# The last two products of an encoder layer: each weight load takes the raw buffer set that comes free first

### Which function is being tuned?

```python
h = rms_norm(x, norm_g)
u = h @ w_in                      # 4096 x 10240: q, k, v and a gate z
o = attention(q, k, v)            # 32 query heads of 128, 8 key/value heads, |t-s| <= 128
x = x + (o * silu(z)) @ w_out     # 4096 x 4096
gate = sigmoid(rms_norm(x, ple_norm_g) @ w_gate)   # 4096 x 4096
return x + (p @ w_proj) * gate    # p is 256 wide
```

### Which lines change?

`turn` goes. For each load, in list order, the set is taken whose second slot is free at the lowest count of `lo_done` (the first of them where two are equal). At the start of each product set 4 is marked as free from the first unit of the ninth quad on. SP's wait for the conversions that read the upper part of `stage` now stands before every use of set 4 in a pair 0.

```diff
     raw_free = [G_OUT * HALVES - RING + s + 1 for s in range(RING)] + [0, 0]
     raw_count = [G_OUT * HALVES // RING] * RING + [0, 0]
-    turn = [0, 2]
     for k, q in enumerate(loads):
-        if (q.pair, k % QUADS) == (0, 9):
-            turn.insert(0, 4)
-        elif (q.stage, q.pair, k % QUADS) == (GATE, 0, 0):
-            turn.remove(4)
-        q.raw = turn.pop(0)
-        turn.append(q.raw)
+        if (q.pair, k % QUADS) == (0, 0):
+            raw_free[RING:] = [table[q.stage][0][8].unit + 1] * 2
+        q.raw = min((0, 2, RING), key=lambda r: raw_free[r + 1])
         q.raw_free = tuple(raw_free[q.raw + h] for h in range(2))
         for h in range(2):
             raw_free[q.raw + h] = q.unit + h + 1
...
                 w = w_out if q.stage == OUT else w_gate
-                if q.raw == RING and q.raw_free[0] == 0 or (q.stage, q.pair) == (GATE, 0) and q.raw == RING:
+                if q.pair == 0 and q.raw == RING:
                     sp.wait_ge(conv_lo, QUADS * (q.stage + 1))
```

### Where does the old version spend its time?

The page is one execution under the profiler, slowest core; times in us unless marked ns, Lnnn a source line. Parts: engine busy times, 40 slices in busy tenths (PEclk is TensorE's granted clock), DMA queues, the critical chain, the costliest instruction groups (busy, mean ns, idle before and its releaser), DMA issues.

```text
span 1743.2 us, 20717 instructions
## 1 busy us (share of the span) xinstructions
PE 1670.9 (96%) x7498; PEld 1360.3 (78%) x7498; DVE 1203.2 (69%) x1369; ACT 884.4 (51%) x1135; POOL 29.0 (2%) x27
## 2 busy tenths in 40 slices
PE   7999999999999999999999999999999899998997
PEld 6888888888888888888888867877777777676675
DVE  7654465665656575666657778887877787877787
ACT  8443445454545545454546555554655545544453
POOL 1000000000000000000000000000000000000000
PEclk9999999999999999999999999999999999999999
DMA  8666665656565655556565557565655564656454
GB/s 291 196 190 194 193 180 169 180 163 191 153 192 167 180 169 172 178 168 180 163 196 165 191 173 241 193 242 171 220 189 193 193 214 152 229 174 212 172 175 169
DMA packets 137741, 328.32 MB, mean 188 GB/s; under 512 B 10576, under 2 KB 14928, under 8 KB 137680
## 3 DMA queue, kind: packets, MB, share of 16 engines
q1 hardware_dynamic: 136688, 327.20, 59.4%
q10 hardware_dynamic: 992, 0.31, 0.1%
HBM read 319.08 MB, written 8.39 MB: 188 GB/s over the span
## 4 chain that ended last, share of the span: by engine, by line
PE 62%; DVE 19%; DMA 12%; ACT 4%; issue 2%; ACTq 0%; SPq 0%; DVEq 0%
PE bank L1354 17%; PE bank L1356 17%; PE bank L1355 17%; DVE w_lo L1072 6%; DMA raw<-in_w_out_dram 4%; DMA raw<-in_w_gate_dram 4%; ACT w_hi L602 3%; PE bank L1510 2%; DVE PT_lo L1072 2%; PE bank L1512 2%; PE bank L1513 2%; DMA stage<-in_w_out_dram 2%; DVE arena L1158 2%; DMA stage<-in_w_gate_dram 2%; DVE qT_lo L1072 2%
## 5 line engine op out<-in xcount | busy, mean ns | idle before, releaser
L847 DVE TENSOR_TENSOR w_lo<-raw,w_hi 128x1024 fp32r<-128x1024 f32 x320 | 391.2, 1223 | 315.4 <-ACT w_hi L509 314.2
L509 ACT ACTIVATE w_hi<-raw 128x1024 fp32r<-128x1024 f32 x320 | 339.2, 1060 | 391.1 <-PE bank L1356 388.3
L1354 PE MATMUL bank<-w_lo,aT_hi 128*128 128x512 f32 x1280 | 502.8, 393 | 8.8 <-DVE w_lo L847 8.8
L1356 PE MATMUL bank<-w_hi,aT_lo 128*128 128x512 f32 x1280 | 499.5, 390 | 0.0
L1355 PE MATMUL bank<-w_hi,aT_hi 128*128 128x512 f32 x1280 | 499.3, 390 | 0.0
L1510 PE MATMUL bank<-w_lo,aT_hi 128*128 128x512 f32 x676 | 272.7, 403 | 49.1 <-DVE w_lo L1072 34.0
L1354 PEld LDWEIGHTS bank<-w_lo,aT_hi 128*128 128x128 f32 x1280 | 241.1, 188 | 57.2 <-issue 8.7
L1356 PEld LDWEIGHTS bank<-w_hi,aT_lo 128*128 128x128 f32 x1280 | 240.9, 188 | 50.8
L1355 PEld LDWEIGHTS bank<-w_hi,aT_hi 128*128 128x128 f32 x1280 | 241.2, 188 | 48.6
L1512 PE MATMUL bank<-w_hi,aT_hi 128*128 128x512 f32 x676 | 264.7, 392 | 0.0
L1513 PE MATMUL bank<-w_hi,aT_lo 128*128 128x512 f32 x676 | 264.1, 391 | 0.0
(11 more groups left out here) (203 smaller groups left out, 1670.7 us busy)
## 6 DMA issues: line engine op xcount, KB each, us to landing
raw<-in_w_in_dram SPq DMA_DIRECT2D x320, 512.0 KB, 3.6
raw<-in_w_out_dram SPq DMA_DIRECT2D x90, 512.0 KB, 6.0
raw<-in_w_gate_dram SPq DMA_DIRECT2D x90, 512.0 KB, 6.6
stage<-in_w_out_dram SPq DMA_DIRECT2D x38, 512.0 KB, 6.4
stage<-in_w_gate_dram SPq DMA_DIRECT2D x38, 512.0 KB, 6.6
out_dram<-arena SPq DMA_DIRECT2D x7, 1024.0 KB, 8.1
stage<-in_xT_dram SPq DMA_DIRECT2D x8, 512.0 KB, 8.4
arena<-in_x_dram SPq DMA_DIRECT2D x4, 1024.0 KB, 10.0
```

Of the source, the lines that this page charges most:

```text
L509: nc.scalar.activation(w_hi[:, i % RING, :], raw[:, i % RING, :], ACT.Copy).then_inc(hi_done, 1)
L847: nc.vector.tensor_tensor(w_lo[:, i % RING, :], raw[:, i % RING, :], w_hi[:, i % RING, :].bitcast(F32), ALU.subtract).then_inc(lo_done, 1)
L1354: nc.tensor.matmul(outs[t][:, :], ahi, wlo, start=first and jj == 0, stop=False)
L1356: last = nc.tensor.matmul(outs[t][:, :], alo, whi, start=False, stop=final and jj == 1)
```

### How long did it take before?

| | us |
|---|---|
| median of three runs | 1744.48 (1742.1 to 1747.62) |
| profiled execution, its own time | 1744.97 |
| its span, first to last instruction | 1743.2 |
| OUT product, matmuls of its pairs 0 to 3 | 959.0 to 1326.9 |
| GATE product, matmuls of its pairs 0 to 3 | 1326.9 to 1734.4 |

### Did it help?

Change in run time: -3.6%.

The changed kernel takes 1683.18 us (median of four runs, 1682.71 to 1683.6), the kernel before 1745.86 in the same comparison (1742.1 to 1747.62). The ratio is 0.9644, with a 95% interval of 0.9626 to 0.9661: 62 us less, 3.6%. The span went from 1743.2 to 1681.3 us. The forecast was 1687.

The account below looks back on a forecast made before the run. PE lost 90.5 us, its rounds held by a 12.1 us circle of load, copy and DVE work against its own 10.2. Rounds 47.5 plus boundaries 10.5 make 58: 1744.5 - 58 = 1686.5, said as 1687; range 1676 to 1703.

Parts of the forecast that it names:

- The rounds: Regular rounds of the last two products: 49.5 of PE's 90.5 us loss lies there and should go nearly whole.
- The circle: A round in OUT: dense landing 6.7, ACT's copy 1.1, DVE's work 4.3, together 12.1 us against PE's 10.2.
- The late loads at the tenth quads: Tenth quad of pair 0: loads that now wait longer cost nothing to 3.5 us a product; 1 taken for each.
- The clock: Granted clock 1.00 (0.98 in the last window), so none of PE's 90.5 us loss is the clock.
- The boundaries: PE's waits between pairs in OUT and GATE, 21 us: gain 0 to 16 depending on DVE's lead, 10.5 taken.
- What could not go: Transposes 6.8, projection waits 6.4, smaller ones 1.6, GATE pair 0 waits 3.2, single waits 2: 20 us stay.
- The wait behind the projections: In each GATE pair PE waits while ACT copies projection results: 1.6 us, four times, counted as staying.
- That the boundaries stay: Rival, chance 0.17: DVE does not get ahead at pair boundaries, only the rounds give 47.5 us: 1697.
- All goes: Rival, chance 0.12: pair boundaries give 16 us, late loads cost nothing, some single waits shrink: 1677.
- Collisions: Rival, chance 0.08: dense halves landing after 8.0 us beside other transfers; perhaps half the rounds stay as they were: 1720.
- No change: Rival, chance 0.03: another equal wait takes over, for instance ACT's copy held by split-weight slots every round: 1744.
- The slower rival: Rival, chance 0.05: dense halves landing after 10.6 us make rounds 12.8 us, 0.7 more; at 40 rounds 1772.

Follow-up runs that it names:

- the kernel with only the old dense wait: The changed kernel with its new sets, but each dense half also waits for the count it had under the rotation: 1742.12 us, ratio 0.9986.
- spread loads and the old wait: The kernel before, each Strassen load held back by two low parts where the next dense load is at least five units away: 1724.14 us, ratio 0.9865.
- the run with bunched loads: The changed kernel, each Strassen load held back until the dense load behind it in the list may go too: 1688.53 us, ratio 0.9687.
- the one with the moved copy: The changed kernel, ACT copying GATE's second projection result one or two weight units later: 1677.4 us, ratio 0.9606.
- the two that were tried: Changed kernel with moved copy, OUT's bank work altered: first three banks emptied one low part earlier, 1678.52 us; or fourth bank emptied sixth, not eighth, 1678.24 us.

### Why was the prediction right, step by step?

*The rounds* held. Of the 61.2 us of loss that went, the boundaries gave 10.7 and the clock 1.1 (both below), which leaves 49.4: all of the 49.5 that the prediction had put there. In OUT pairs 1 to 3 nothing is lost outside the transposes (1.7 us) and one bank wait (0.58 + 0.16 + 0.11 = 0.85): 2.6 together, the whole loss measured. The circle as drawn is confirmed from both sides, by the kernel with only the old dense wait (12.5 us, no gain) and by the chain at 10.5 us with spread loads and the old wait.

*The late loads at the tenth quads* were mis-sized: 1 us for each product was taken off, so 47.5. They cost nothing that can be seen: no new wait for a low part appeared there, and the rounds gave the full 49.5. The ninth quad's second half landed after 3.9 us in both products, the low end of the bound.

*The clock* was put at nothing, and that was not quite so. The window with 0.98 holds a stretch of 3.4 us, from 1636.0 on, in which the granted clock was 0.50, the 1.2 GHz level, and the matmuls stepped by some 0.42 us; PE had waited 1.58 and 0.30 us just before (timeline of the kernel before, GATE pair 3):

```profile
1637.98 0.63 PE L1513 MATMUL bank<-w_hi,aT_lo 128*128 128x512 f32 x1
1638.40 0.63 PE L1510 MATMUL bank<-w_lo,aT_hi 128*128 128x512 f32 x1
```

The 18th matmul behind the pair's first one starts 6.51 us after it, in GATE pairs 1 and 2 after 5.45, so the stretch cost 1.06 us. The prediction counted it among the waits of this boundary (the 2.4 in its "1.4 to 2.4 soon after"). The changed kernel has no such stretch in its last two products.

*The boundaries* were forecast to give 10.5 us. Without the clock they had cost 19.8. Left are 4 x 0.85 in OUT, and in GATE waits of 0.31 to 0.63, 0.30 and 0.36 us, which with the hidden parts come to 2.1, 1.8 and 1.8, 9.1 together. So 10.7 went. That the number fits so well is in part luck. The prediction had 16 for the case that DVE is as far ahead as the slots let it be, and discounted that to 10.5 in case it is not. DVE did get that far ahead: the first bank wait in OUT is gone, and ACT, on which DVE waits there, itself waits for a slot. It is the rest that was put too low. A later bank takes 0.85 in OUT and not 0.3, and in GATE 1.8 to 2.1 stay and not 1.3, since the waits of 0.30 and 0.36 us behind the first one are as long as before.

*What could not go* was put at 20 us. The remaining loss is 29.3, less 9 at the boundaries: 20. The wait behind the projections is 1.34 us in the changed kernel's timeline of PE, the value of the earlier trace rows:

```profile
1425.74 0.50 PE L1506 MATMUL bank<-w_lo,ext_hi 128*128 128x512 f32 x1 [1.34 <-DVE w_lo L1068]
```

It could go after all, by moving the copy: about 6 us. "Not removable" was true of this change only.

The sum said 58 and came to 61.2 in the traces: 2 us of late loads that cost nothing, 1.1 of clock and 0.2 of boundaries.

*One reading of the rows* was loose. "Each further half adds 1.6 at most" spreads the step from 3.7 to 8.4 us evenly. In the kernel before the dense second half took 6.7 us, 3.0 more than the first, with the two Strassen halves issued behind it. And of the "3.7 to 5 us each" only the dense halves kept (4.1 and 4.5 in the median); the Strassen halves took 5.2 and 5.4.

*The rivals.* That the boundaries stay (1697) is excluded by 5.6 us where 14.7 were. All goes (1677) is 6 us away: it needed the boundaries whole. Collisions (1720) fell, since 117 of the 156 dense halves land in under 5 us. It was also priced too high by its own figures. It had half of the rounds stay as they were at a landing of 8.0 us, but 8.0 + 2.2 is PE's 10.2 and not the old 12.1, and in the run with bunched loads OUT's round with 7.7 and 8.0 us lost nothing. Landings of 8.0 in half of the rounds were not run; with a median of 5.6 the cost was 5 us. No change (1744) named a real wait: ACT does wait for slots now, 132.3 us of it as the profile's row has it, but PE sets that pace and loses nothing in a round. Waits of ACT in the changed kernel's last two products:

```profile
ACT w_hi L598 <- PE bank L1509: 132.3, 122, 2.5
...
ACT w_hi L598 <- DMA raw<-in_w_gate_dram: 10.3, 5, 4.1
ACT w_hi L598 <- DMA raw<-in_w_out_dram: 7.0, 4, 3.6
```

ACT's waits for loads into `raw`, 70.5 us for `w_out` and 66.4 for `w_gate` before, are down to 7.0 and 10.3. The slower rival (1772) needed landings of 9.9 us in every round; medians of 4.4 to 5.4 leave nothing of it. The rule of the Trainium skill named there (DMA: Bandwidth & Descriptors, "Issuing engines are not separate DMA queues") does hold here: in the run with bunched loads dense halves land after 5.6 us in the median, and after 7.7 to 8.0 with a reload between them, where a half that is alone takes 3.9. Once the circle is short it has a small price, 5 us in that run.

*What would show it.* Weight loads fill 69.70 of 85.10 us in OUT pair 2, 82%, and pairs 2 and 3 last 85: as forecast. GATE pairs 1 and 2 have 92.1 (91 to 93 forecast), pair 3 has 90.1, below it. Neither sign of being wrong came: one dense half of 156 took 8.0 us to land (in GATE pair 0), and no new wait showed at the tenth quads.

### What carries over to other kernels?

A buffer's turn is a dependency: write down for each load which piece of work frees its buffer, and follow the circle of landing, copies, release and next load. If it is longer than the busiest engine's round, give that load the buffer whose last user is earliest; from the point where it is shorter, an earlier release or a faster landing gives little, here 5 us each of 62. Hold a load that is wanted late away from one that is wanted soon, but first shorten the circle: here that was worth twice as much. A wait at a boundary that is made of one engine's total work did not yield to another order of it in the two that were tried.

### What did the runs show that I had not expected?

The kernels that turn in a circle with a transfer scatter, and those that PE paces don't. On the same code the kernel before ran from 1736.0 to 1749.4 us in one comparison of 19 runs, and the one with the old dense wait from 1733.6 to 1746.1 in ten. The changed kernel's four runs lie within 0.9 us, and 16 runs of the one with the moved copy within 1.9. That the scatter of the landings is what goes into the time, and only where PE waits for them, fits this but was not shown by itself. A part of it is the clock: the mean granted clock of the runs of the kernel before lies between 0.996 and 0.999, that of the runs PE paces at 0.998 or 0.999, and by the price above (1.06 us for 3.4 us at the lower level, which is 0.001 of the mean) the 0.003 between them are some 3 us, an estimate. PE waits longer in these kernels, and the clock falls behind some of the waits. A wide spread over runs is thus a hint, and not more, of what bounds a kernel.

And the same bytes went through in less time though the transfer engines had no less to do. The DMA share rose from 0.59 to 0.69 in OUT pair 2, which is 56 us busy of 94.6 before and 59 of 85.1 after. What fell is the time from issue to landing, since fewer loads are queued behind each other.
